# Two transformer blocks on one core: half products in every tile step of block one, latents between dense products, and a residual on VectorE alone

### Which function is being tuned?

```python
def hybrid_layer(x, pos, g_pre, w_in, sinks, conv_w, conv_b, g_cq, w_uq, g_ckv, w_ukv, g_grp, w_out, g_post):
    h = rmsnorm(x, g_pre) @ w_in
    (a_q, a_k, a_v, b_b, b_c, b_x, c_q, c_kv, c_kr, d_q, d_k, d_v, gate) = jnp.split(h, SPLIT_IDX, axis=-1)
    ya = swa_sink_attention(...)        # window of 128, 4 heads
    yb = short_gated_conv(b_b, b_c, b_x, conv_w, conv_b)
    yc = mla(c_q, c_kv, c_kr, pos, g_cq, w_uq, g_ckv, w_ukv)   # latents: norm(c_q) @ w_uq, norm(c_kv) @ w_ukv, rope
    yd = stick_breaking_attention(...)  # 4 heads, cumulative sums of log_sigmoid(-z)
    y = jnp.stack([ya, yb, yc, yd], axis=2)
    y = rmsnorm(y, g_grp.reshape(N_GROUPS, GROUP_WIDTH)).reshape(b, s, D_MIX)
    y = y * jax.nn.silu(gate)
    return x + rmsnorm(y @ w_out, g_post)
```

### What does the change do?

In block one the order of the dense products is j alone (`product_of` goes), and the latents leave banks 0 and 1 for banks 3, 4 and 5, between products 13, 14, 15. A half product stands in each of the 18 tile steps, one ahead of them, and the last five in the units; the attention values are transposed in two pieces inside the steps 5 and 7. The first two products of w_out begin beside the last two units. Copies, norms, gates and weight parts on ScalarE and VectorE are moved to match. At each residual (both blocks) the gain is applied when Z is taken out of PSUM, VectorE multiplies two chunks by the broadcast 1/rms at once, and VectorE alone adds all chunks to X. `two(t, i, n)` is the view of chunks 2i and 2i+1, `one_of` adds an axis of one.

```diff
-def product_of(j):
...
-    return j if j < 16 else j + 8
+LATENT_BANKS = (3, 4, 5, 3, 4, 5, 3, 4)
...
+                def latent_bank(i):
+
+                    if i >= 3:
+                        pe.wait_ge(*(at("qc_in", i - 2) if i < 7 else at("kvc_in", 1)))
+                    return ps[LATENT_BANKS[i]]
+
+                def latent_query(h):
+
+                    bank = latent_bank(h)
+                    for k in range(2):
+                        pe.wait_ge(*at("lat_ready", k + 1))
+                        mm = pe.matmul(bank[0:M_K, :], mw[:, 256 + k * 384 + h * M_K:256 + k * 384 + (h + 1) * M_K],
+                                       H[CQ + k], start=k == 0, stop=k == 1)
+                    mm.then_inc(sm["lat_up"], 1)
+
+                def latent_key(h):
+
+                    bank = latent_bank(4 + h)
+                    pe.wait_ge(*at("lat_ready", 3))
+                    pe.matmul(bank, mw[:, 1024 + h * P:1024 + (h + 1) * P], H[CKV],
+                              start=True, stop=True).then_inc(sm["lat_up"], 1)
...
                 for j in range(8, 14):
                     h_product(j)
                 sums(2, "lat_summed", 1, [(("lat_squared", 3), SQ[2])])
-                for j in range(14, 16):
-                    h_product(j)
-                n = 16
                 pe.wait_ge(*at("params", 32))
-
-                for h in range(M_H):
-                    acc = acc_begin(n)
-                    for k in range(2):
-                        pe.wait_ge(*at("lat_ready", k + 1))
-                        mm = pe.matmul(acc[0:M_K, :], mw[:, 256 + k * 384 + h * M_K:256 + k * 384 + (h + 1) * M_K],
-                                       H[CQ + k], start=k == 0, stop=k == 1)
-                    mm.then_inc(sm["acc_ready"], 1)
-                    n += 1
-                for h in range(M_H):
-                    acc = acc_begin(n)
-                    pe.wait_ge(*at("lat_ready", 3))
-                    pe.matmul(acc, mw[:, 1024 + h * P:1024 + (h + 1) * P], H[CKV],
-                              start=True, stop=True).then_inc(sm["acc_ready"], 1)
-                    n += 1
+                for h in range(3):
+                    latent_query(h)
+                h_product(14)
+                latent_query(3)
+                latent_key(0)
+                latent_key(1)
+                h_product(15)
+                latent_key(2)
+                latent_key(3)
...
-                pieces = [(j, part) for j in range(16, 20) for part in range(2)]
-                for s in range(TN // 2 + 2):
-                    if s < TN // 2:
-                        scores(s)
-                    if s == 0:
-                        pe.wait_ge(*at("sum_read", 3))
-                        swap(0, KR, at("acc1_free", 4))
-                    elif s < 5:
-                        swap(s, QH[s - 1], at("qc_in", s))
-                    if s % 2 and pieces:
-                        half_product(*pieces.pop(0))
-                    if 0 <= s - 1 < TN // 2:
-                        probs_t(2 * s - 2)
-                        probs_t(2 * s - 1)
-                    if 0 <= s - 2 < TN // 2:
-                        values_p(s - 2)
-                assert not pieces
...
-                for u in range(len(U) + 1):
-                    if u < len(U):
-                        z_scores(u)
-                        half_product(20 + u, 0)
-                    if u in (2, 4, 6):
-                        group_sum(u // 2 - 1)
-                    if u == 5:
-                        stick_values(0)
-                    if u >= 1:
-                        keep_sums(u - 1)
-                    if u < len(U):
-                        half_product(20 + u, 1)
-                stick_values(1)
-
-                accs = acc_begin(36), acc_begin(37)
-                pe.wait_ge(*at("w_hi", NH + 2))
-                pe.wait_ge(*at("w_lo_a", NH + 2))
-                pe.wait_ge(*at("w_lo_b", NH + 2))
-
+                pieces = [(j, part) for j in range(16, NH) for part in range(2)]
+
+                def piece():
+
+                    half_product(*pieces.pop(0))
+
+                values(0)
+                values(1)
+                piece()
+                values(2)
+                values(3)
+                for s in range(TN // 2 + 2):
+                    if s < TN // 2:
+                        scores(s)
+                    elif s == TN // 2:
+                        z_scores(0)
+                    if s == 0:
+                        swap(0, KR, at("vt_copied", 4))
+                    elif s < 5:
+                        swap(s, QH[s - 1], at("qc_in", s))
+                    elif s in (5, 7):
+                        latent_values(s // 2 - 2)
+                    piece()
+                    if 0 <= s - 1 < TN // 2:
+                        probs_t(2 * s - 2)
+                        probs_t(2 * s - 1)
+                    if 0 <= s - 2 < TN // 2:
+                        values_p(s - 2)
+
+                accs = ps[0], ps[1]
...
-                high_pair(range(3))
+                for u in range(1, len(U) + 1):
+                    if u < len(U):
+                        z_scores(u)
+                    if pieces:
+                        piece()
+                    if u == 7:
+                        acc_begin(28)
+                        acc_begin(29)
+                        pe.wait_ge(*at("w_hi", NH + 2))
+                        pe.wait_ge(*at("w_lo_a", NH + 2))
+                        pe.wait_ge(*at("w_lo_b", NH + 2))
+                        high_pair(range(2))
+                    elif u == 8:
+                        high_pair(range(2, 4))
+                    if u in (2, 3, 4):
+                        group_sum(u - 2)
+                    if u == 5:
+                        stick_values(0)
+                    keep_sums(u - 1)
+                stick_values(1)
+                high_pair(range(4, 6))
+                low_one(0, range(6))
                 group_sum(3)
-                high_pair(range(3, 6))
-                low_one(0, range(6))
                 low_one(1, range(6))
                 high_pair(range(6, KD))
                 for i in range(2):
                     low_one(i, range(6, KD)).then_inc(sm["acc_ready"], 1)
                 for c in range(2, KD):
-                    product3(36 + c, NH + c)
+                    product3(28 + c, NH + c)
...
+                def query_copy(h):
+
+                    act.wait_ge(*at("lat_up", h + 1))
+                    nc.scalar.activation(QH[h][0:M_K, :], ps[LATENT_BANKS[h]][0:M_K, :], ACT.Copy).then_inc(sm["qc_in"], 1)
+
+                def key_copy(h):
+
+                    bank = ps[LATENT_BANKS[4 + h]]
+                    act.wait_ge(*at("lat_up", 5 + h))
+                    nc.scalar.activation(KH[h][0:64, :], bank[0:64, :], ACT.Copy)
+                    nc.scalar.activation(VM_IN[h][64:128, :], bank[64:128, :], ACT.Copy).then_inc(sm["kvc_in"], 1)
...
-                    if s % 4 == 0 and s >= 4:
-
-                        j = 15 + s // 4
+                    if s % 2 == 0:
+
+                        j = 16 + s // 2
                         if j % 2 == 0:
-                            take(product_of(j), H[SLOT_TO_H[j]])
+                            take(j, H[SLOT_TO_H[j]])
                         w_high(j + 2)
...
-                    if s % 4 == 0 and s >= 4:
-                        j = 15 + s // 4
-                        if j % 2:
-                            take(product_of(j), H[SLOT_TO_H[j]])
-                        w_low(j + 2)
-                    if s >= 13:
-                        if s == 13:
-                            dve.wait_ge(*at("acc0_free", 14))
-                        short_conv(s - 13)
...
+                    if s % 2 == 0:
+                        j = 16 + s // 2
+                        if j % 2:
+                            take(j, H[SLOT_TO_H[j]])
+                        w_low(j + 2)
+                    if s >= 7:
+                        if s == 7:
+                            dve.wait_ge(*at("acc0_free", 10))
+                        short_conv(s - 7)
...
-                for u in range(len(U) + 1):
-                    if u >= 1:
-                        w_low(21 + u)
-                        take(product_of(19 + u), H[GATE + u - 1])
-                    if u < len(U):
-                        hp, k = U[u]
-                        w = T - k * P
-                        dve.wait_ge(*at("z_ln", u + 1))
-                        nc.vector.scalar_tensor_tensor(both(sp_ts[hp], k), z_both(w), 0.0, lz_both(u, w),
-                                                       ALU.max, ALU.add).then_inc(sm["sp_done"], 1)
-                        modulation(16 + u)
-                    if u == 0:
-                        for step in range(5, 10):
-                            short_conv(step)
-                    if u in (3, 5, 7):
-                        group_norm(u // 2 - 1)
+                for u in range(len(U)):
```

(224 more changed lines are left out.)

44 lines of the change are left out of this document (28 added, 16 removed).

### What did one profiled run look like?

The page is one execution under the profiler, slowest core; times in us unless marked ns, Lnnn a source line. Parts: engine busy times, 40 slices in busy tenths (PEclk is TensorE's granted clock), DMA queues, the critical chain, the costliest instruction groups (busy, mean ns, idle before and its releaser), DMA issues.

```text
span 2574.3 us, 35112 instructions
## 1 busy us (share of the span) xinstructions
PE 2356.9 (92%) x11902; PEld 1827.4 (71%) x11902; DVE 1637.8 (64%) x2793; ACT 1022.3 (40%) x1663; POOL 757.6 (29%) x470
## 2 busy tenths in 40 slices
PE   7988989988988889979989899999899898999997
PEld 5656666656667689966756678888667566788885
DVE  7765488664486667545566476766655663767665
ACT  4333543334534356543243244442332432444421
POOL 3201154201153256631101423334411014233343
PEclk9989999989998999989999999999989999999998
DMA  5401224401243145541210234446422102344464
GB/s 210 171 20 55 99 107 142 149 33 58 82 158 100 62 143 180 180 166 63 90 50 1 90 107 147 144 142 222 161 106 91 50 1 90 107 147 141 145 219 141
DMA packets 81121, 293.98 MB, mean 114 GB/s; under 512 B 9026, under 2 KB 10467, under 8 KB 79045
## 3 DMA queue, kind: packets, MB, share of 16 engines
q1 hardware_dynamic: 80964, 292.03, 32.8%
HBM read 289.90 MB, written 2.10 MB: 113 GB/s over the span
## 4 chain that ended last, share of the span: by engine, by line
PE 81%; DVE 10%; ACT 4%; issue 3%; POOL 1%; DMA 1%; ACTq 0%; SPq 0%; DVEq 0%; POOLq 0%
PE banks L1095 7%; PE banks L1093 7%; PE banks L1089 7%; PE banks L1118 4%; PE banks L1112 4%; PE banks L1111 4%; PE banks L826 3%; PE banks L827 3%; PE banks L831 3%; PE banks L986 2%; DVE banks L1591 2%; PE banks L1016 2%; PE banks L1005 2%; PE banks L538 2%; PE banks L539 2%
## 5 line engine op out<-in xcount | busy, mean ns | idle before, releaser
L1390 ACT ACTIVATE wh_t<-ring 128x1024 fp32r<-128x1024 f32 x264 | 279.0, 1058 | 484.5 <-PE banks L1095 298.0
L1837 DVE TENSOR_TENSOR wl_t<-ring,wh_t 128x512 fp32r<-128x512 f32 x264 | 200.7, 761 | 282.7 <-ACT wh_t L1390 278.1
L2162 POOL TENSOR_TENSOR wl_t<-ring,wh_t 128x512 fp32r<-128x512 f32 x132 | 221.8, 1682 | 502.1 <-ACT wh_t L1390 502.0
L2204 POOL TENSOR_TENSOR wl_t<-ring,wh_t 128x512 fp32r<-128x512 f32 x132 | 236.3, 1790 | 398.7 <-ACT wh_t L1390 398.7
L2126 POOL TENSOR_TENSOR wl_t<-ring,wh_t 128x512 fp32r<-128x512 f32 x72 | 127.8, 1778 | 526.1 <-ACT wh_t L1175 526.1
L1095 PE MATMUL banks<-xl_t,wh_t 128*128 128x512 f32 (+1 forms) x960 | 203.0, 354 | 0.0
L1089 PE MATMUL banks<-xh_t,wh_t 128*128 128x512 f32 (+1 forms) x960 | 203.0, 354 | 0.0
L1093 PE MATMUL banks<-xh_t,wl_t 128*128 128x512 f32 (+1 forms) x960 | 202.9, 354 | 0.0
L1111 PE MATMUL banks<-gh_t,wh_t 128*128 128x512 f32 (+1 forms) x528 | 180.6, 354 | 1.0 <-ACT wh_t L1390 1.0
L1112 PE MATMUL banks<-gl_t,wh_t 128*128 128x512 f32 (+1 forms) x528 | 180.3, 354 | 0.0
L826 PE MATMUL banks<-xh_t,wh_t 128*128 128x512 f32 (+1 forms) x480 | 177.8, 383 | 1.8 <-ACT wh_t L1390 1.6
(11 more groups left out here) (371 smaller groups left out, 4794.1 us busy)
## 6 DMA issues: line engine op xcount, KB each, us to landing
ring<-w_d SPq DMA_DIRECT2D x338, 512.0 KB, 4.1
m_t<-wmod_d SPq DMA_DIRECT2D x160, 512.0 KB, 3.5
qh_t<-tables_d SPq DMA_DIRECT2D x6, 1024.0 KB, 4.8
m_t<-tables_d SPq DMA_DIRECT2D x6, 1024.0 KB, 7.5
par<-p_d SPq DMA_DIRECT2D x4, 696.0 KB, 5.5
x_t<-x_in_d SPq DMA_DIRECT2D x4, 512.0 KB, 7.3
big<-tables_d SPq DMA_DIRECT2D x2, 1024.0 KB
out_d<-x_t SPq DMA_DIRECT2D x4, 512.0 KB, 2.8
```

The costliest lines, as they stand in the source:

```text
L1390: nc.scalar.activation(WH[j % 2], slot2(j), ACT.Copy).then_inc(sm2["w2_hi"], 1)
L2162: pool.tensor_tensor(WL[j % 2][:, 0:512], slot2(j)[:, 0:512], WH[j % 2][:, 0:512].bitcast(F32), ALU.subtract).then_inc(sm2["w2_lo_a"], 1)
L2204: pool.tensor_tensor(WL[q % 2][:, 0:512], slot2(24 + q)[:, 0:512], WH[q % 2][:, 0:512].bitcast(F32), ALU.subtract).then_inc(sm2["w2_lo_a"], 1)
```

### How long did it take before?

| what | value |
|---|---|
| time, median of 3 | 2581.43 us |
| the profiled execution, its span | 2576.27 us, 2574.3 us |
| busy share PE, PEld, DVE, ACT, POOL | 92%, 71%, 64%, 40%, 29% |
| mean granted clock | 0.962 |
| HBM read, mean rate | 289.90 MB, 113 GB/s |

### Faster or slower?

Run time went down by 0.68%.

The changed kernel takes 2562.94 us (median of four, 2558.84 to 2565.79) against 2580.61 us: 17.7 us less, ratio 0.9932, 95% interval [0.9916, 0.9948]. The profiled execution spans 2561.3 us, 13.0 less than before.

What follows compares the result with a forecast made beforehand. TensorE was taken to set block one's pace, losing some 36 us per layer to idle time and clock. About 20 us net per layer, 40 in all, plus about 8 from the residual, gave 2533 us, range 2508 to 2562.

Steps and rivals of the forecast that it cites:

- about 20 us in each layer of block one: Block one: net gain per layer from moving dense products into the tile steps and between the latents, 40 us in all.
- Ten more half products fill the idle time of the tile steps: Tile steps: 27.5 us of products move into about 28 us of idle time and lost clock; steps stay near 100 us.
- The latents, at 4 us: Latents of block one: placing them between dense products gives about 4 us per layer.
- The emptied units give back 10 us: Units: about 27.5 us of products leave 55.8 us; 10 us returned because ScalarE's and VectorE's chain then sets the pace.
- no idle time: Units before the change: TensorE loses no idle time and about 2.2 us of clock per layer.
- the lost clock of the latents and steps: Block one, per layer: the granted clock costs TensorE about 9.0 us in the tile steps and 2.5 us in the latents.
- the slower outcome: Block one: if VectorE lengthens all 36 steps by 1.5 us and units fall to low clock, about 2600 us; slower 0.05.
- The residual's 8 us: Residuals of both blocks: six full tails, two in block one and four in block two, save about 8 us.
- A price of 1.3 us: Each residual tail: a pair of chunks falls from 2.9 to 2.6 us on VectorE; four pairs give 1.3 us.

### Why was the prediction right in direction and wrong in size?

The forecast was 2533 us, 48 us less than before: about 20 us in each layer of block one from dense products that fill TensorE's idle time, and 8 us from the residual. The measured time is 2562.94 us, 17.7 us less and just above the range of 2508 to 2562.

**Ten more half products fill the idle time of the tile steps: this is the step that failed.** The prediction let ten half products of 2.75 us, 27.5 us per layer, go into 28 us of idle time and lost clock, with the steps staying near 100 us. From the first scores to the last attention values of these steps layer 0 took 100.1 us before and 117.0 us after. TensorE's idle time there fell only from 19.3 to 12.8 us and its lost clock from 9.0 to about 1, so the steps returned some 14 us instead of 27.5. Most of the idle time was no room for products: ScalarE's exponentials of a step wait for the transposes of the step before, the next scores wait for the exponentials, and the half product stands ahead of those transposes. TensorE waited for the exponentials 11.6 us before and 9.7 us after, 14 times each, and a step of one width took 4.78 us without a half product and 7.13 us with one. This is read from the traces and the order of the code; no run put the products behind the transposes. The latents, at 4 us, were right: they lost 5.8 us before and lose 0.9 us now.

**The emptied units give back 10 us: a term that was too small.** From those values to the last values of the stick-breaking units TensorE's idle time and lost clock rose from 3.1 to 17.1 us, so the units gave back 14.0 us, and the stretch of w_out behind them 1.7. In layer 0 some 4 us of gain are left instead of about 20. Two things were wrong in the term. First, the units were taken to end at 290.0 us, with a length of 55.8; they ran to 330.9, so the stage was 96.7 us long, with 44.7 us of VectorE in it instead of 20.3. Second, "no idle time" was read as room to take 27.5 us out. With 12.6 us of dense matmuls cut from each layer's units the kernel before became only 12.8 us faster, not 25 in two layers: TensorE was 99% busy there, but the chain through ScalarE and VectorE was hardly shorter.

**The main cause of the small gain: half of what was moved found no room in the tile steps, and side work that dense products had hidden came onto the path of the units.** The first part is the 14 us instead of 27.5 above. For the second, ScalarE and VectorE do a unit's exponentials, logarithm and softplus in the same queues as the sigmoids, norms, gates and modulation. The eight gate sigmoids and four table loads of each layer, left out, brought the kernel before nothing (ratio 1.0001 [0.9988, 1.0014]) and the changed kernel 10.6 us (2552.33 us). With VectorE's modulation, norms and gates cut to 8 columns as well it took 2543.74 us, 19.2 us less than the changed kernel, and its stretch from the first unit's scores to the units' last values 85.6 us instead of 94.5. What holds up TensorE in the remaining 10.2 us of idle time and lost clock per layer was not tested; the trace puts 3.2 us of it in the last two tile steps, and points to the units' own activations for the rest.

**The clock was part of both sides.** The prediction counted the lost clock of the latents and steps as gain, and that came: 12.0 us per layer up to the first unit's scores. It also named a fall of the clock in the emptied units, but only for the slower outcome. It came although the kernel became faster: 0.98 became 0.93 from there on, 4.7 us per layer.

**The residual's 8 us: the sum held by luck, not by its terms.** Put alone into the kernel before, it gave 8.4 us (ratio 0.9970 [0.9956, 0.9983]). The prediction spread that over six tails at 1.3 us. In the changed kernel three tails gain 2.1 us each, and one gains as much just behind it, where two small additions no longer run beside GpSimd; that is about 8.4 us. The other two gain nothing, and three of the six are not shorter themselves: GpSimd's additions are gone, but GpSimd then makes weight parts beside VectorE, and one addition grows from 0.69 to 1.75 us and one paired product from 1.22 to 2.29. A price of 1.3 us came from taking the paired product at twice a single one, 1.28 us; it takes 1.15 to 1.22 us.

### What carries over to other kernels?

Idle time is room for filler work only if the filler does not delay what ends the wait: a product placed ahead of the transposes lengthened its step here by 2.35 of its 2.75 us. Before a wait is filled, follow it back to the work that releases it, and keep the filler from standing ahead of that work; products behind the transposes were not tried here.

A stage in which TensorE is fully busy is not a store of spare time: before dense work is moved out of it, add up the chain of its other engines, side work included, from the first instruction to the last, for the stage is not likely to become shorter than that. Side work that moved filler had hidden is the first thing to look at; moving it along, or placing it behind the links of the chain in each queue, was not tried here. Price a stage by windows whose two ends are found in the timeline, not guessed.

### What was not expected of the hardware?

Two engines can be nearly level without the profile showing it: in the kernel before, the units had 1.2 us of idle time in 96.7, and yet only half of the matmuls cut from them showed in the time.

VectorE's addition of one chunk to another takes 0.69 us alone, 1.64 us beside GpSimd's addition of 1.71 us, and 1.75 us beside GpSimd's weight part. The Trainium skill, "SBUF — State Buffer", section "SBUF: two separate sides", describes a port pair that these two engines share and lock for a whole instruction instead of splitting its bandwidth. The trace agrees: each hit by a weight part costs VectorE about 1.07 us at once, and the additions after it take 0.69 us again.

A table load of ScalarE takes 1.28 us, four of them 5.1 us in each layer's units. The Trainium skill, "ScalarE: Activation LUTs", section "What ACT_TABLE_LOAD costs", has 1283 ns for the load and a drain on top, about 2.66 us in all. For the load the trace agrees; the drain it doesn't show, since the activation before ends at 266.45 us, the load starts at 266.47, and the next activation starts at 267.77.
